# A row table of its own for the last dilated phase

### What is the reference?

```python
def prompt_layer(x, slopes, pre_w, w_in, sb_b, sb_w, dl_w, w_out, post_w):
    h = rmsnorm(x, pre_w)
    q_sb, k_sb, v_sb, g_sb, q_dl, k_dl, v_dl, g_dl = in_projection(h, w_in)
    o_sb = stick_breaking_prompt(q_sb, k_sb, v_sb, sb_b)
    res = [dilated_prompt(q_dl, k_dl, v_dl, slopes, w, r) for (w, r) in DILATIONS]
    o_dl = combine_by_denominator([a for a, _ in res], [c for _, c in res])
    m = mix_out(o_sb, g_sb, o_dl, g_dl, sb_w, dl_w, w_out)
    y = x + rmsnorm(m, post_w).astype(x.dtype)
...
def stick_breaking(q, k, v, q_pos, bias):
    z = jnp.einsum('bqhd,bshd->bhqs', q, k, preferred_element_type=F32) * (HEAD_DIM ** -0.5)
    z = z + bias.astype(F32)[None, :, None, None]
    log_keep = jnp.where(mask, jax.nn.log_sigmoid(-z), 0.0)
    log_remain = lax.cumsum(later, axis=3, reverse=True)
    a = jnp.where(mask, jnp.exp(jax.nn.log_sigmoid(z) + log_remain), 0.0)
    return jnp.einsum('bhqs,bshd->bqhd', a.astype(v.dtype), v, preferred_element_type=F32)
```

### Which lines change?

The last phase gets a table of slots of its own. Blocks 6 and 7 of it are scored from slot 22 of the late phase, and blocks 5, 4 and 3 (five pieces more, for both heads) follow there up to slot 39; blocks 2, 1 and 0 are left at slots 2, 4 and 7 of the last phase. The exponentials and the products with the reciprocals follow 1 and 2 slots later (two more for the second head), as they did. Row (head 0, block 4), which shared its place with row (0, 6), is put in the last phase where the running sums of the sb phases were, and waits for the last subtraction of the sb rows (`sb_diff`). The semaphore `probable` becomes two, one for sb and one for dl rows. The last phase's rows from index 6 on multiply with a reciprocal held in `small`, as all other rows do, and no longer with one in PSUM. The spread of the projection over the slots of the late phase is worked out anew from the table.

```diff
--- before.py
+++ after.py
@@ -112,9 +112,11 @@
     _at += P * (_n + 1)
 WORK_LEN = _at
 ROW_OFF[0, 4] = ROW_OFF[0, 6]
+ROW_OFF_LAST = {**ROW_OFF, (0, 4): WORK_LEN}
 FREE_AT = {(h, n): (-1, STEP_END[(h, n // 2)]) for h, n in ROWS}
 FREE_AT[0, 4] = (0, STEP_END[(0, 3)])
 FREE_AT[0, 6] = (-1, STEP_END[(0, 2)])
+FREE_AT_LAST = {**FREE_AT, (0, 4): None}
 K_LOADS, V_LOADS = (16, 8), (17, 9)
 
 STORED = (64 + 192 + 16, 64 + 16 + 32)
@@ -123,19 +125,24 @@
 
 NS = 2 * NSTEPS
 HIGH_AT = {14 + 2 * e: e for e in range(8)}
-PIECE_SLOT = [-15, -12, -9, -6, 2, 5, 8, 11, 14, 17, 20, 22]
-LEAD_FROM = NS + PIECE_SLOT[0]
-ROW_SLOT = [PIECE_SLOT[PIECES.index((n, n // 4))] + 2 * h for h, n in ROWS]
-
-
-def pieces_at(s):
-
-    return [(off, p) for off in (0, 1) for p, at in enumerate(PIECE_SLOT) if at == s - NS * off]
-
-
-def rows_at(s, lag):
-
-    return [(off, r) for off in (0, 1) for r, at in enumerate(ROW_SLOT) if at + lag == s - NS * off]
+PIECE_SLOT = {"main": [-15, -12, -9, -6, 2, 5, 8, 11, 14, 17, 20, 22], "last": [-18, -15, -13, -11, -9, -7, -5, -3, -1, 2, 4, 7]}
+LEAD_FROM = NS + PIECE_SLOT["main"][0]
+ROW_SLOT = {name: [at[PIECES.index((n, n // 4))] + 2 * h for h, n in ROWS] for name, at in PIECE_SLOT.items()}
+
+
+def tables_of(units):
+
+    return ((0, "last" if units == "last" else "main"), (1, "last" if units == "late" else "main"))
+
+
+def pieces_at(s, units):
+
+    return [(off, p) for off, name in tables_of(units) for p, at in enumerate(PIECE_SLOT[name]) if at == s - NS * off]
+
+
+def rows_at(s, lag, units):
+
+    return [(off, r) for off, name in tables_of(units) for r, at in enumerate(ROW_SLOT[name]) if at + lag == s - NS * off]
 
 
 def piece_columns(p):
@@ -160,10 +167,10 @@
     return 2048 if kind == "M" else 800
 
 
-def slot_cost(s, first):
-
-    cost = 0
-    for _, p in pieces_at(s):
+def slot_cost(s, name):
+
+    cost, first = 0, name == "first"
+    for _, p in pieces_at(s, name):
         cost += 3 * piece_columns(p) + 300
     if not first:
         if s % 2 == 0:
@@ -173,10 +180,10 @@
     return cost
 
 
-def shares(units, first, haste=1.0):
-
-    start = LEAD_FROM if first else 0
-    own = [slot_cost(s, first) for s in range(start, NS)]
+def shares(units, name, haste=1.0):
+
+    start = LEAD_FROM if name == "first" else 0
+    own = [slot_cost(s, name) for s in range(start, NS)]
     costs = [unit_cost(u) for u in units]
     total, n, done, used, out = sum(own) + sum(costs), 0, 0.0, 0.0, []
     for x in range(len(own)):
@@ -190,7 +197,7 @@
     return [[]] * start + out
 
 
-SHARE = {"first": shares(UNITS_FIRST[FIRST_V:], True), "main": shares(UNITS, False), "late": shares(UNITS_LATE, False, 1.2), "last": [last_units(s) for s in range(NS)]}
+SHARE = {"first": shares(UNITS_FIRST[FIRST_V:], "first"), "main": shares(UNITS, "main"), "late": shares(UNITS_LATE, "late", 1.2), "last": [last_units(s) for s in range(NS)]}
 
 
 def finished(units):
@@ -363,7 +370,7 @@
         bias_set = sem("bias_set")
         scored = sem("scored")
         copied = sem("copied")
-        probable = sem("probable")
+        probable = [sem(f"probable{b}") for b in range(2)]
         turned = sem("turned")
         high_set = sem("high_set")
         low_set = sem("low_set")
@@ -440,10 +447,15 @@
 
             eng.sem_inc(held[name], 1)
 
-        def row_tile(r):
+        def row_offset(kind, i, h, n):
+
+            return (ROW_OFF_LAST if (kind, i) == ("dl", NPAIR - 1) else ROW_OFF)[h, n]
+
+        def row_tile(kind, i, r):
 
             h, n = ROWS[r]
-            return work[:, ROW_OFF[h, n]:ROW_OFF[h, n] + P * (n + 1)]
+            at = row_offset(kind, i, h, n)
+            return work[:, at:at + P * (n + 1)]
 
         def turn_bank(name, item, odd):
 
@@ -809,15 +821,17 @@
             def turn_rows(ph, k, name, before_name, odd):
 
                 h, g, c = STEPS[k]
+                kind = "sb" if ph % 2 else "dl"
                 if c == 0:
-                    pe.wait_ge(probable, NROWS * (ph - 1) + max(ROWS.index((h, 2 * g)), ROWS.index((h, 2 * g + 1))) + 1)
+                    pe.wait_ge(probable[(ph - 1) % 2], NROWS * ((ph - 1) // 2) + max(ROWS.index((h, 2 * g)), ROWS.index((h, 2 * g + 1))) + 1)
                 bank_free(ph, name, before_name, TURNS[name].index(("T", k)))
                 bank = turn_bank(name, ("T", k), odd)
                 for x in range(step_columns(k) // P):
                     kb, n = 2 * c + x // 2, 2 * g + x % 2
                     if c == g and x == 2:
                         n = 2 * g + 1
-                    last = mm(bank[:, P * x:P * x + P], work[:, ROW_OFF[h, n] + P * kb:ROW_OFF[h, n] + P * kb + P], ident,
+                    at = row_offset(kind, (ph - 1) // 2, h, n) + P * kb
+                    last = mm(bank[:, P * x:P * x + P], work[:, at:at + P], ident,
                               start=True, stop=True, is_transpose=True)
                 last.then_inc(turned, 1)
 
@@ -853,7 +867,7 @@
                 for g in groups:
                     if g == 0 and j == 0:
                         pe.wait_ge(big_free, NBIG * 8)
-                        pe.wait_ge(probable, NROWS * 8)
+                        pe.wait_ge(probable[1], NROWS * NPAIR)
                     if g == 0:
                         pe.wait_ge(k_in[j % 2], K_LOADS[j % 2] * 16 * (j // 2 + 1))
                     if g >= 2:
@@ -933,7 +947,7 @@
                 for s in range(first, NS):
                     if first == 0 and s % 2 == 0:
                         turn_rows(ph, s // 2, units, units_before, 1 - br)
-                    for off, p in pieces_at(s):
+                    for off, p in pieces_at(s, units):
                         if lead if off else not first:
                             score(*row_of(kind, i, off), p)
                     project(ph, SHARE[units][s], units, units_before, 1 - br)
@@ -1161,7 +1175,7 @@
 
             def soften(kind, i, r):
 
-                row, n = row_tile(r), P * (ROWS[r][1] + 1)
+                row, n = row_tile(kind, i, r), P * (ROWS[r][1] + 1)
                 h, m = ROWS[r]
                 act.wait_ge(copied, NPIECES * (phase_of(kind, i) - 1) + 2 * PIECES.index((m, m // 4)) + h + 1)
                 if kind == "dl":
@@ -1178,7 +1192,7 @@
             def probability(i, r):
 
                 act.wait_ge(sb_diff, NROWS * i + r + 1)
-                av(row_tile(r), row_tile(r), ACT.Exp).then_inc(probable, 1)
+                av(row_tile("sb", i, r), row_tile("sb", i, r), ACT.Exp).then_inc(probable[0], 1)
 
             def copy_keys(n, bank):
 
@@ -1248,12 +1262,12 @@
                 for s in range(first, NS):
                     if first == 0 and s % 2 == 0:
                         high_part(ph - 1, s // 2, units, int(kind == "sb"))
-                    for off, r in rows_at(s, 1):
+                    for off, r in rows_at(s, 1, units):
                         if not (last if off else first):
                             soften(*row_of(kind, i, off), r)
                     follow(*ended_at(now, then, s, 1))
                     evacuate(*ended_at(now, then, s, 0))
-                    for off, r in rows_at(s, 4):
+                    for off, r in rows_at(s, 4, units):
                         k_, i_ = row_of(kind, i, off)
                         if k_ == "sb" and not (last if off else first):
                             probability(i_, r)
@@ -1516,11 +1530,13 @@
                         dve.wait_ge(table_in[h], 16 * i + 16)
                 for h in range(2):
                     r = ROWS.index((h, n))
-                    when, step = FREE_AT[h, n]
-                    if c == 0 and not (before(a, 1) and when < 0):
-                        dve.wait_ge(turned, NSTEPS * (a + when) + step)
+                    free = (FREE_AT_LAST if (kind, i) == ("dl", NPAIR - 1) else FREE_AT)[h, n]
+                    if c == 0 and free is None:
+                        dve.wait_ge(sb_diff, NROWS * NPAIR)
+                    elif c == 0 and not (before(a, 1) and free[0] < 0):
+                        dve.wait_ge(turned, NSTEPS * (a + free[0]) + free[1])
                     dve.wait_ge(scored, NPIECES * a + 2 * p + h + 1)
-                    row = row_tile(r)[:, 512 * c:512 * c + cols]
+                    row = row_tile(kind, i, r)[:, 512 * c:512 * c + cols]
                     if kind == "sb":
                         b, past = small[:, 20 + h:21 + h], cols - P if final else cols
                         if past:
@@ -1549,18 +1565,11 @@
                     back = sums[:, r % 2, 0:P * (ROWS[r][1] + 1)][:, ::-1]
                     ve.tensor_tensor_scan(back, back, back, 0.0, ALU.add, ALU.max).then_inc(sb_sum, 1)
                     return
-                row = row_tile(r)
+                row = row_tile(kind, i, r)
                 dve.wait_ge(dl_exp, NROWS * i + r + 1)
-                if isinstance(i, int) and i == NPAIR - 1 and r >= 6:
-
-                    share = proj_bank[:, 0, r:r + 1]
```

(14 more changed lines are left out.)

### Where does the old version spend its time?

One profiled execution on the slowest core, in us unless ns is written; L12 is line 12 of the kernel. 1 busy time (PEld: TensorE's weight loads), 2 busy tenths in 40 slices (PEclk: granted clock), 3 DMA queues, 4 the chain that ended last, 5 costly groups with the idle time before them and its releaser, 6 DMA issues.

```text
span 862.9 us, 15273 instructions
## 1 busy us (share of the span) xinstructions
PE 809.1 (94%) x5544; PEld 711.8 (82%) x5544; DVE 569.7 (66%) x1166; ACT 470.4 (55%) x918; POOL 302.7 (35%) x250
## 2 busy tenths in 40 slices
PE   3999999999989999999999999989998888999997
PEld 2888889989879899898889989988887675777775
DVE  5747887686768776767786776768877874323433
ACT  6516665544576664447665544565755874434432
POOL 2225554221444532215454322254520442322321
PEclk9999999999999999999999999989999899899999
DMA  9131121212312221322131213311312855677621
GB/s 289 44 106 51 44 57 49 77 45 80 112 37 47 78 75 35 91 83 66 34 90 35 67 43 94 104 33 43 83 50 84 301 162 160 215 216 236 207 74 49
DMA packets 140237, 83.02 MB, mean 96 GB/s; under 512 B 44418, under 2 KB 134274, under 8 KB 139906
## 3 DMA queue, kind: packets, MB, share of 16 engines
q1 hardware_dynamic: 138498, 69.46, 27.9%
q10 hardware_dynamic: 1664, 12.58, 4.3%
HBM read 64.98 MB, written 25.43 MB: 105 GB/s over the span
## 4 chain that ended last, share of the span: by engine, by line
PE 71%; issue 8%; DVE 7%; ACT 7%; POOL 4%; SPq 2%; DMA 1%; DVEq 0%; ACTq 0%; POOLq 0%
PE proj_bank L722 13%; PE proj_bank L724 11%; PE proj_bank L723 11%; PE sc_bank L969 9%; PE sc_bank L805 6%; PE sc_bank L820 6%; PE o_bank L841 3%; PE o_bank L840 3%; DVE work L1550 2%; PE sc_bank L755 2%; PE o_bank L903 2%; PE proj_bank L847 2%; POOL work L1806 2%; DVE split L1504 1%; PE sc_bank L1013 1%
## 5 line engine op out<-in xcount | busy, mean ns | idle before, releaser
L722 PE MATMUL proj_bank<-h_hi,w_hi 128*128 128x384 f32 (+1 forms) x768 | 277.1, 361 | 0.0
L724 PE MATMUL proj_bank<-h_hi,w_lo 128*128 128x384 f32 (+1 forms) x768 | 253.3, 330 | 0.0
L723 PE MATMUL proj_bank<-h_lo,w_hi 128*128 128x384 f32 (+1 forms) x768 | 253.1, 329 | 0.0
L1504 DVE TENSOR_TENSOR split<-sc_bank,split 128x512 fp32r<-128x512 f32 (+1 forms) x160 | 101.5, 634 | 112.7 <-ACT split L1160 111.3
L722 PEld LDWEIGHTS proj_bank<-h_hi,w_hi 128*128 128x128 f32 x768 | 146.6, 191 | 23.4 <-issue 20.1
L1806 POOL TENSOR_TENSOR work<-work 128x896 f32<-128x896 f32 (+7 forms) x64 | 94.4, 1480 | 176.4 <-DVE work L1550 171.1
L723 PEld LDWEIGHTS proj_bank<-h_lo,w_hi 128*128 128x128 f32 x768 | 146.8, 191 | 2.2 <-issue 2.2
L724 PEld LDWEIGHTS proj_bank<-h_hi,w_lo 128*128 128x128 f32 x768 | 145.9, 190 | 0.0
L1160 ACT ACTIVATE split<-sc_bank 128x512 fp32r<-128x512 f32 (+1 forms) x160 | 87.4, 547 | 94.6 <-PE sc_bank L820 94.1
L820 PE MATMUL sc_bank<-consts,work 128*128 128x128 f32 x576 | 93.2, 281 | 18.1 <-ACT work L1181 16.4
L1780 POOL CAST w_hi<-w_raw 128x512 fp32r<-128x512 f32 x64 | 49.8, 778 | 162.9 <-PE proj_bank L724 108.3
(11 more groups left out here) (163 smaller groups left out, 1331.8 us busy)
## 6 DMA issues: line engine op xcount, KB each, us to landing
w_raw<-in_w_in_dram SPq DMA_DIRECT2D x64, 256.0 KB, 2.8
work<-in_x_prompt_dram SPq DMA_DIRECT2D x8, 512.0 KB, 7.7
tables<-in_c_prompt_table_dram ACTq DMA_DIRECT2D x8, 512.0 KB, 4.0
out_dram<-in_cache_k_dil_dram ACTq DMA_DIRECT2D x8, 512.0 KB, 3.9
out_dram<-in_cache_v_dil_dram ACTq DMA_DIRECT2D x8, 512.0 KB, 4.1
kc<-in_cache_k_sb_dram SPq DMA_DIRECT2D x64, 64.0 KB, 1.9
vc<-in_cache_v_sb_dram SPq DMA_DIRECT2D x64, 64.0 KB
wo_raw<-in_w_out_dram SPq DMA_DIRECT2D x8, 512.0 KB, 9.3
```

Source lines behind the costliest of these rows:

```text
L722: mm(o, w_hi[s][:, k, :], h_hi[:, k, c0:c0 + n_all], start=(k == 0), stop=False)
L723: mm(o, w_hi[s][:, k, :], h_lo[:, k, c0:c0 + n_all], start=False, stop=False)
L724: last = mm(o, w_lo[s][:, k, :], h_hi[:, k, c0:c0 + n_all], start=False, stop=(k == NK - 1))
L1504: ve.tensor_tensor(a_lo[:, k % 2, 0:n], turn_bank(name, ("T", k), odd)[:, 0:n], a_hi[:, k % 2, 0:n].bitcast(F32), ALU.subtract).then_inc(l ...
```

### What were the times without the change?

| what | value |
|---|---|
| time, median of 3 | 865.12 us (860.51 to 865.27) |
| span of the profiled execution | 862.9 us |
| PE busy | 809.1 us, 94% |
| DVE busy | 569.7 us, 66% |
| ACT busy | 470.4 us, 55% |
| POOL busy | 302.7 us, 35% |
| share of PE in the chain that ended last | 71% |

### Did it help?

The kernel now needs 0.62% more time.

The changed kernel takes 867.99 us (median of 13 runs, 864.25 to 872.64), the kernel before 864.11 us (median of 13, 860.51 to 865.71). The ratio is 1.0062, with a 95% interval of 1.0044 to 1.0080: slower by 0.6%, where 3 us less were forecast. The profiled execution of the changed kernel took 871.77 us at a mean clock of 0.977, so it is one of the slower of the 13: six of them took 870.22 to 872.64 us at 0.975 to 0.979, the other seven 864.25 to 867.99 us at 0.982 to 0.989. What its profile shows of the clock is not what the median run had.

The account below looks back on a forecast made before the run. TensorE was taken to bound the stretch ahead, DVE and ACT to hold it up at the late phase's end. Late phase 5 us longer, last phase 7 shorter, 2 net, counted as 3 in all: 865.1 - 3 = 862 us, range 856 to 867.

Parts of the forecast that it names:

- the late phase ends about 5 us later: Late phase: about 9 us of DVE and 4 us of TensorE work moved in, some 2.3 us of holes; ends about 5 us later.
- The last phase gives back some 7 us by slot 22: Last phase, slots 0 to 22: shrink by about 7 us, from 4 us of moved work and 3 us of holes.
- the holes, 3 us of which were to go: Last phase, slots 0 to 22: 3 us in which TensorE waited for row copies were to disappear.
- the slow stretch: Clock of 0.53 from 680 to 685 us: perhaps less time at it, a gain without its own size.
- The output weights hold the first output products, and come later if the late phase does: Output projection: weights issued at 674.73 us, first product not before 687.8 us; chain not shorter, later if late phase is.
- The removed PSUM operand: Last phase's row products: counted as part of the step from 2 us net to 3 us gain, without its own size.
- The rival that was named: Late phase: DVE becomes its limit, it ends 9 us later, weights too; about 867 us; no chance of its own given.
- the expected gain: Whole kernel: 2 us net, 3 us in all with the PSUM operand and perhaps less slow-clock time.

### Why was the prediction wrong?

The forecast was 862 us, faster by 3; the kernel takes 867.99 us, ratio 1.0062 [1.0044, 1.0080].

**The main cause.** Each attention phase is cut into 40 slots, in which every engine works in a fixed order. The new table puts the first score piece of block 6 into the slot of the late phase (the last but one) that also holds the last stick-breaking piece. Both write the same two PSUM banks, with no other product between them, so TensorE stands still until DVE has copied the first one out: 2.93 us in the profile after, none before. In that profile its clock then stood at 0.50 for 5 us and at 0.80 for 2.5 us more. With this piece alone one slot later (two units of the projection moved with it, into the slot of the wait) the kernel took 865.07 us, ratio 1.0009 [0.9989, 1.0029]: about 3 of the 4 us of loss between the medians came back with one number. In the two profiles the late phase fell from 86.4 to 80.0 us with the same 484 products of TensorE, 5.5 of the 6.4 us being busy time at the higher clock. That is more than the median run lost: the profiled run of the changed kernel took 871.77 us at a mean clock of 0.977, and seven of the 13 took 867.99 us or less at 0.982 or more.

That the copy is so late there is partly the work of the new spread of the projection: it puts a weight split of GpSimd (1.27 + 1.29 us) ahead of the subtraction for which ACT, then DVE, then TensorE wait. With the old spread and all pieces as changed, the wait was 1.53 us and the time 866.30 us, ratio 1.0040 [1.0024, 1.0056]; this interval overlaps that of the changed kernel, so the share of the spread, 1.7 us between the medians, is likely and not certain. The same piece moved alone into that slot, in the old table, with the PSUM form of the product, also waited 1.53 us and cost nothing between the medians and 1 us by the ratios: 865.05 us, ratio 1.0020 [1.0003, 1.0037], where the same kernel without that move took 865.06 us, ratio 1.0009 [0.9992, 1.0026]. How the rest of the loss divides between the meeting and the other pieces stays open, and so does how often the clock falls behind such a wait: it fell behind 2.93 us and, in the kernel with the old spread, behind 1.53 us, and it did not fall behind 1.53 us in the kernel with the one piece and in one with only blocks 6 and 7 scored early, nor behind 1.17 us.

**The step that failed: the late phase ends about 5 us later.** It was summed from busy times: 9 us of DVE work and 4 us of TensorE work moved, less the holes. In the profile the late phase was 10.0 us longer (86.4 against 76.5 us). The sum had no term for a wait made by order: two pieces for one pair of banks. Nor had it one for the clock behind such a wait. The windows at 630 to 635 us and at 657.5 to 662.5 us have TensorE busy throughout at a clock of 0.50, so each of these 10 us did half the work, a loss of 5 us. DVE's load was there in the last slots (4.90 of 5 us busy from 650 to 655 us), but not in the wait at 626.6 us: from 627.5 to 630 us DVE is busy for 1.21 of 2.5 us. With the first piece one slot later the late phase was 3.6 us longer than before (80.0 us): without the meeting this term comes out, and a little below 5.

**The last phase gives back some 7 us by slot 22.** From its start to its first output product it took 39.0 us before (651.8 to 690.8) and 35.0 us after (663.35 to 698.31), and 34.5 us with the first piece one slot later: 4 to 4.5 us shorter, and not 7. TensorE's busy time fell there by 5.2 us (34.95 to 29.79 us, at mean clocks of 0.91 and 0.94; 4 us had been estimated), but the holes, 3 us of which were to go, grew from 4.1 to 5.2 us. They are there in another form: from 685 to 695 us TensorE works 4.89 us, with value products that wait for copies of ACT, while ACT waits for the output weights (1.57 us) and converts them (1.06 us each). Nor did the slow stretch go (a clock of 0.53 from 680 to 685 us before), for which some gain had been allowed: in the profile after, the clock is 0.50 from 695 to 700 us.

**The output weights hold the first output products, and come later if the late phase does.** Right in its direction: issued 9.6 us later, landed when ACT needed them (its wait for them ended the 1.57 us at 689.96 us). How much they hold wasn't shown: with the weights issued ahead of the stores of y the kernel took 878.61 us, as the load of y then came last. That they can hold more is seen in the kernel with only blocks 6 and 7 scored early (870.90 us): ACT waited 4.08 us for them, TensorE 3.88 us behind it, and its clock stood at 0.50 from 682.5 to 695 us.

**The removed PSUM operand counted as a small gain.** The sign was wrong for the place where the kernel before used it. With the slots of before and all else changed, the kernel took 866.85 us, ratio 1.0040 [1.0024, 1.0055]; with the PSUM form put back in it 865.06 us, ratio 1.0009 [0.9992, 1.0026]. Beside weight splits of GpSimd that take about 1.3 us each, the product of DVE on memory alone takes 1.13 to 1.29 us for 128 columns, and the one that reads PSUM 0.29 us. In the changed kernel the form on memory alone is harmless: its last row is ready at 686 us, 5 us ahead of these splits, and takes 0.29 us too. The Trainium skill, "SBUF — State Buffer", section "SBUF: two separate sides", says that DVE, in a mode that uses two ports, and GpSimd take one pair of ports as an exclusive lock for a whole instruction. The trace agrees: a product of 384 columns that begins beside an instruction of GpSimd lasts 2.07 us and ends 0.2 us behind it. The Trainium skill, "VectorE: DVE Perf Modes", section "Why PSUM operands drop a tier", says that an operand in PSUM rules out the mode that needs both read ports. The 0.29 us that the PSUM form keeps beside GpSimd agree, though the two forms are different instructions too, which no run separates.

**The rival that was named** (DVE becomes the limit of the late phase, which ends 9 us later: 867 us) came close to the numbers, but by luck. With the first piece one slot later DVE is as loaded, busy for 9.8 of the 10 us from 645 to 655 us, and yet the late phase is 80.0 us, the clock there 1.00, and the kernel at 865.07 us. So that load was not the cause.

**Where the expected gain went.** Without the meeting the change is worth nothing that the runs show (1.0009), though TensorE has about 5 us less to do in the last phase: the 4.5 us by which the last phase is shorter stand against the 3.6 us by which the late phase is longer. What TensorE saves, it does in the late phase, whose last ten slots (30 to 39) hold no projection work and in which scores wait for DVE's copies of the piece before (0.86, 0.72 and 1.61 us at 649.63, 652.44 and 655.63 us in the profile after).

### What carries over to other kernels?

When work is moved into a slot, look at what else in the slot uses the same bank, and at what has to be copied out between them; busy shares of DVE and TensorE say nothing of it. A wait of TensorE is priced with the clock behind it, read from short windows, and not by its length alone; and the profile of one run is set against the clocks of the others before its loss is taken for that of the median. And where a cost model spreads other work by the moved pieces, compare the order of every engine, GpSimd too: here the spread put a weight split ahead of a subtraction on which three engines waited.

An odd form of an instruction, as a reciprocal kept in PSUM, may be there because of another engine: before it is made uniform, look at which engine works beside it.

### What did the runs show of the hardware?

- DVE's product with a per-row factor on memory alone takes 0.55 us for 640 columns when GpSimd is idle, and, in single instances, 1.30 us for 640 and 2.07 us for 384 columns when GpSimd works on memory. The product that reads its factor from PSUM takes 0.82 us for 640 columns and 0.55 us for 384 beside the same work of GpSimd.
- After a pause of TensorE of 2.93 us its clock was 0.50 for at least 5 us, with TensorE busy. Behind pauses of 1.53 us it fell in one profile and not in two others. The mean clock of a run goes with its time: the runs of the changed kernel reach from 864.25 us at 0.989 to 872.64 us at 0.977, and their mean clock is 0.981 against 0.985 of the kernel before.
